# A recurrence's products in a new order, its helper operations on other engines, and the attentions' inverse row sums turned as half blocks

### Which function is being tuned?

```
def _rwkv7_step(S, inp):
    r, w, k, v, kk, b = inp
    sa = jnp.einsum('bhvk,bhk->bhv', S, kk)
    S = S * w[:, :, None, :] - sa[..., None] * b[:, :, None, :] + v[..., None] * k[:, :, None, :]
    return S, jnp.einsum('bhvk,bhk->bhv', S, r)

def _rwkv_bidir(rin, S0_f, S0_b):
    S_f, y_f = lax.scan(_rwkv7_step, S0_f, ...)
    S_b, y_b = lax.scan(_rwkv7_step, S0_b, ..., reverse=True)
    return S_f, S_b, y_f + y_b

# every attention, for a block of queries
p = jax.nn.softmax(q @ k.T + bias, axis=-1)
out = p @ v            # in the second block times silu(gate)
```

### What was edited?

In the recurrence:
- `H`, the next chunk's `x0` and `S2` stand between `x4` and `y5`; `z` goes behind the next chunk's `y1`; `tK` and `tB` stand ahead of `P0`, and `tV` ahead of `x5`.
- The first half of `G`, which needs the state alone, is made ahead of `z`, as 24 products of 64x64 blocks in place of 12 of 64x128.
- `Z` is made by VectorE, in its queue at the place of `x0`, for all chunks and no longer by GpSimd; the scaled state `Hc` is made by GpSimd and no longer by VectorE.
- The copies of `x5` are split between ScalarE and VectorE.

In the attentions VectorE makes the inverse row sums and spreads them itself, behind the first scores of a step. Where an item has more than one chunk and the last is under 512 keys wide, they are turned as two more half blocks of the last chunk's turn and copied with it by ScalarE, 128 columns more. This holds for all 80 items over the grid's queries in the second block and for 12 of the first block's 32. The other items keep the 128x128 transpose.

```diff
@@ -2550,7 +2551,7 @@
         self.vT = take(2, self.nkt * P)
         self.sems, self.start, self.ahead = sems, start, ahead
         self.p = [[take(self.width) for _ in range(2)] for _ in range(3)]
-        self.pt = [take(2 * self.width) for _ in range(2)]
+        self.pt = [take(2 * self.width + P) for _ in range(2)]
...
@@ -2635,8 +2635,17 @@
         out = []
         for g in range(self.rounds(n)):
             out += [f"m{n + 2}_{g}_{j}" for j in range(2)] if g < self.groups(n + 2) else []
+            out += [f"r{n}"] if g == 0 and self.real(n) else []
             out += [f"out{n - 1}"] if g == 0 and self.real(n - 1) else []
-        return out + ([f"nm{n + 2}"] if self.real(n + 2) else []) + ([f"r{n}"] if self.real(n) else [])
+        return out + ([f"nm{n + 2}"] if self.real(n + 2) else [])
+
+    def carries(self, n):
+        return self.groups(n) > 1 and self.chunks(n)[-1][1] < 512
+
+    def carried(self, n):
+
+        at = 1024 * (self.groups(n) - 1) + 2 * self.chunks(n)[-1][1]
+        return self.pt[n % 2][:, at:at + P]
...
-            if n >= 0:
-                if n >= 2:
-                    pool.wait_ge(E.sem, E.at(0, f"pv{n - 2}"))
-                pool.wait_ge(Dv.sem, Dv.at(0, f"r{n}"))
-                wide = self.wide_inv[:, n % 2, :].rearrange("p (j d) -> p j d", j=2)
-                pool.tensor_copy(wide, self.inv[:, 2 * (n % 2):2 * (n % 2) + 2, :].broadcast_to([P, 2, 64])).then_inc(self.s_pool.sem, 1)
...
@@ -2747,12 +2750,14 @@
             for x in range(len(src[0])):
                 c = 4 * g + x
                 for j in range(2):
-                    pe.matmul(ps[HALF[j], bank, 0:P], self.vT[:, it % 2, tiles[c] * P + 64 * j:tiles[c] * P + 64 * j + 64],
-                              src[j][x], start=(c == 0), stop=(c == len(tiles) - 1), skip_group_check=True)
+                    ins = pe.matmul(ps[HALF[j], bank, 0:P], self.vT[:, it % 2, tiles[c] * P + 64 * j:tiles[c] * P + 64 * j + 64],
+                                    src[j][x], start=(c == 0), stop=(c == len(tiles) - 1), skip_group_check=True)
+            if g == self.groups(n) - 1 and self.carries(n):
+                ins.then_inc(E.sem, 1)
 
         def factors(n):
 
-            pe.wait_ge(O.sem, O.at(0, f"w{n}"))
+            pe.wait_ge(Dv.sem, Dv.at(0, f"r{n}"))
             pe.transpose(ps[:, self.value_bank, P:2 * P], self.wide_inv[:, n % 2, :], ident).then_inc(E.sem, 1)
...
+                    if g == self.groups(n) - 1 and self.carries(n):
+                        pe.wait_ge(Dv.sem, Dv.at(0, f"r{n}"))
+                        ins = halves(out, 2 * m, self.wide_inv[:, n % 2, :])
                     ins.then_inc(E.sem, 1)
                 if g == 0 and self.real(n - 1):
                     values(n - 1, self.groups(n - 1) - 1)
-                    factors(n - 1)
+                    if not self.carries(n - 1):
+                        factors(n - 1)
...
-                        act.wait_ge(E.sem, E.at(0, f"pv{n - 2}"))
-                    copy(self.pt[n % 2][:, 1024 * g:1024 * g + 2 * w], 2 * w).then_inc(A.sem, 1)
+                        act.wait_ge(Dv.sem, Dv.at(0, f"out{n - 2}"))
+                    more = P if g == self.groups(n) - 1 and self.carries(n) else 0
+                    copy(self.pt[n % 2][:, 1024 * g:1024 * g + 2 * w + more], 2 * w + more).then_inc(A.sem, 1)
...
+                if g == 0 and self.real(n):
+                    for sem, value in self.cleared if n == 0 else ():
+                        dve.wait_ge(sem, value)
+                    dve.wait_ge(A.sem, A.at(0, f"e{n}_1"))
+                    if n >= 2:
+                        dve.wait_ge(E.sem, E.at(0, f"t{n - 2}_{self.groups(n - 2) - 1}" if self.carries(n - 2) else f"pv{n - 2}"))
+                    wide = self.wide_inv[:, n % 2, :].rearrange("p (j d) -> p j d", j=2)
+                    inv = self.inv[:, 2 * (n % 2):2 * (n % 2) + 2, :]
+                    dve.reciprocal(inv, self.sum[:, 2 * (n % 3):2 * (n % 3) + 2, :])
+                    dve.drain()
+                    dve.tensor_copy(wide, inv.broadcast_to([P, 2, 64])).then_inc(Dv.sem, 1)
                 if g == 0 and self.real(n - 1):
                     it, q, _ = self.items[n - 1]
                     bank = ps[:, self.value_bank, :]
                     dve.wait_ge(E.sem, E.at(0, f"pv{n - 1}"))
                     if n >= 3:
                         dve.wait_ge(Dv.sem, Dv.at(0, f"out{n - 3}"))
-                    rec = self.rec[:, n % 2, :]
+                    rec, factor = self.rec[:, n % 2, :], self.carried(n - 1) if self.carries(n - 1) else bank[:, P:2 * P]
                     if self.gate is not None:
                         self.wait_load(dve, it)
-                        dve.tensor_tensor(rec, bank[:, P:2 * P], self.gate[:, self.slot(it), q * P:(q + 1) * P], ALU.mult)
+                        dve.tensor_tensor(rec, factor, self.gate[:, self.slot(it), q * P:(q + 1) * P], ALU.mult)
+                        dve.drain()
+                    elif self.carries(n - 1):
+                        rec = factor
                     else:
-                        dve.tensor_copy(rec, bank[:, P:2 * P])
-                    dve.drain()
+                        dve.tensor_copy(rec, factor)
+                        dve.drain()
                     dve.tensor_tensor(self.out(it, q), bank[:, 0:P], rec, ALU.mult).then_inc(Dv.sem, 1)
...
-            if self.real(n):
-                dve.wait_ge(A.sem, A.at(0, f"e{n}_1"))
-                if n >= 2:
-                    dve.wait_ge(O.sem, O.at(0, f"w{n - 2}"))
-                dve.reciprocal(self.inv[:, 2 * (n % 2):2 * (n % 2) + 2, :], self.sum[:, 2 * (n % 3):2 * (n % 3) + 2, :]).then_inc(Dv.sem, 1)
...
+        self.turns = list(self.prod)
+        for n in range(NCH):
+            self.turns.remove(f"G@{n}")
+            self.turns.insert(self.turns.index(f"z@{n}"), f"G@{n}")
+        self.place = {p: i for i, p in enumerate(self.turns)}
+        self.copies = [p for p in self.prod if self.on_act(p)]
+        for n in range(NCH - 1):
+            self.copies.remove(f"z@{n}")
+            self.copies.insert(self.copies.index(f"xT0@{n + 1}") + 1, f"z@{n}")
...
+    def on_dve(self, p):
+
+        return p[:3] == "x5@" or not self.on_act(p)
+
     def order(self, n):
 
         inv, state, ahead, rows = 0 <= n < NCH, n > 0, n + 1 < NCH, n >= self.skip
         mine = lambda text, on=True: [f"{x}@{n}" for x in text.split()] if inv and on else []
         past = lambda text, on=True: [f"{x}@{n - 1}" for x in text.split()] if state and on else []
-        out = mine("y1 xT0") + past("G") + mine("x1 S0") + mine("RB1", rows) + mine("y2 xT1") + past("U") + mine("x2 S1 y3 xT2") + past("P0") + mine("x3")
         later = lambda text: [f"{x}@{n + 1}" for x in text.split()] if ahead else []
-        out += later("L0 L1") + mine("y4 xT3") + past("P1") + mine("x4")
-        out += mine("y5 xT4") + past("H", inv) + later("x0") + mine("RB0", rows) + mine("x5 xT5")
-        return out + mine("S2 y6 tV tK tB z")
+        out = mine("y1") + past("z") + mine("xT0") + past("G") + mine("x1 S0") + mine("RB1", rows) + mine("y2 xT1") + past("U") + mine("x2 S1")
+        out += mine("y3 xT2 tK tB") + past("P0") + mine("x3") + later("L0 L1") + mine("y4 xT3") + past("P1") + mine("x4")
+        out += past("H", inv) + later("x0") + mine("S2 y5 xT4") + mine("RB0", rows)
+        return out + mine("tV x5 xT5 y6")
...
+            if n > 0:
+                pool.wait_ge(Dv.sem, Dv.at(0, f"H@{n - 1}"))
+                pool.tensor_tensor(hex6(b["Hc"]), hex6(b["H"]), self.fc[:, n, :].unsqueeze(2).broadcast_to([P, 6, 64]), ALU.mult).then_inc(s.sem, 1)
             m = n + 1
             if m < NCH:
-                Z = flat12(b["Z"])
-                if n >= 0:
-                    pool.wait_ge(E.sem, E.at(0, f"x0@{n}"))
                 pool.wait_ge(A.sem, A.at(0, f"L1@{m}"))
-                if m:
-                    pool.tensor_tensor(Z, flat12(b[f"AT{m % 2}"]), twelve(self.c.const("negT64")), ALU.mult)
-                    pool.drain()
-                    pool.tensor_tensor(Z, Z, ident, ALU.add).then_inc(s.sem, 1)
...
+        def state_q(n):
+            st = O if n else Dv
+            pe.wait_ge(st.sem, st.at(0, f"Hc@{n}"))
+            out = start(f"G@{n}")
+            for i, (d, j) in enumerate(pairs):
+                for c, p in ((0, 0), (1, 1), (1, 0), (0, 1)):
+                    mm(out[HALF[c], p, 64 * i:64 * i + 64], head("Q", d, p, j, n)[:, HALF[c]], sq("Hc", p, 0, i),
+                       first=(i == 0), last=False)
+
         def state_g(n):
-            pe.wait_ge(Dv.sem, Dv.at(0, f"Hc@{n}"))
             pe.wait_ge(Dv.sem, Dv.at(0, f"S2@{n}"))
             pe.wait_ge(A.sem, A.at(0, f"tV@{n}"))
-            out = start(f"G@{n}")
-            for i, (d, j) in enumerate(pairs):
-                for p in range(2):
-                    mm(out[:, p, 64 * i:64 * i + 64], head("Q", d, p, j, n), sq("Hc", p, 0, i), first=(i == 0), last=False)
```

(107 more changed lines are left out.)

1 line of the change is left out of this document (removed).

### What did one profiled run look like?

The page is one execution under the profiler, slowest core; times in us unless marked ns, Lnnn a source line. Parts: engine busy times, 40 slices in busy tenths (PEclk is TensorE's granted clock), DMA queues, the critical chain, the costliest instruction groups (busy, mean ns, idle before and its releaser), DMA issues.

```text
span 4224.4 us, 86296 instructions
## 1 busy us (share of the span) xinstructions
PE 3971.7 (94%) x36672; PEld 2364.7 (56%) x36672; DVE 2271.0 (54%) x3937; ACT 1547.2 (37%) x2591; POOL 763.6 (18%) x953
## 2 busy tenths in 40 slices
PE   8999899899999999999989989899999988998998
PEld 4444875444444444555558876664454437886663
DVE  5773456687343123577544335557678653344556
ACT  2221565200000011233235556663234225556762
POOL 0001311000110000010123332240001114332240
PEclk9999999999999999999999999999999989999999
DMA  4432012344341554344443211222345442222231
GB/s 131 137 111 80 2 71 101 119 145 138 124 155 58 190 184 137 107 170 151 172 140 85 72 53 63 78 82 95 105 162 173 172 150 71 71 60 69 75 103 69
DMA packets 349565, 468.01 MB, mean 111 GB/s; under 512 B 55383, under 2 KB 252791, under 8 KB 348224
## 3 DMA queue, kind: packets, MB, share of 16 engines
q1 hardware_dynamic: 298176, 266.26, 20.5%
q0 software_dynamic: 51008, 196.23, 13.3%
HBM read 328.14 MB, written 147.86 MB: 113 GB/s over the span
## 4 chain that ended last, share of the span: by engine, by line
PE 84%; DVE 6%; ACT 4%; issue 3%; DVEq 1%; DMA 1%; POOL 0%; POOLq 0%; ACTq 0%; SPq 0%
PE psum L492 22%; PE psum L1081 13%; PE psum L708 12%; PE psum L3527 11%; PE psum L2734 5%; PE psum L2750 4%; PE psum L463 3%; PE psum L2720 3%; PE psum L3065 2%; PE psum L2037 1%; ACT arena L2796 1%; PE psum L3569 1%; ACT arena L2817 1%; PE psum L2756 1%; PE psum L433 1%
## 5 line engine op out<-in xcount | busy, mean ns | idle before, releaser
L492 PE MATMUL psum<-arena 128*128 128x512 f32 x2352 | 1030.4, 594 | 8.5 <-DVEq L222 3.6
L492 PEld LDWEIGHTS psum<-arena 128*128 128x128 f32 x2352 | 444.5, 190 | 553.5 <-issue 538.0
L3527 PE MATMUL psum<-arena 64*64 64x64 f32 (+7 forms) x16704 | 539.0, 242 | 58.2 <-issue 33.7
L1081 PE MATMUL psum<-arena 128*128 128x512 f32 x1344 | 583.4, 595 | 9.4 <-DMA arena<-w_down 3.9
L708 PE MATMUL psum<-arena 128*128 128x512 f32 x1232 | 536.7, 596 | 5.9 <-POOLq L222 3.8
L3527 PEld LDWEIGHTS psum<-arena 64*64 64x64 f32 (+2 forms) x16704 | 463.1, 142 | 128.3 <-issue 68.2
L1081 PEld LDWEIGHTS psum<-arena 128*128 128x128 f32 x1344 | 254.6, 191 | 328.3 <-issue 319.2
L708 PEld LDWEIGHTS psum<-arena 128*128 128x128 f32 x1232 | 232.6, 190 | 303.3 <-issue 293.0
L2847 DVE CUSTOM_DVE_ANT_0 arena<-psum,arena 128x512 f32<-128x512 f32 (+3 forms) x532 | 293.4, 591 | 195.1 <-PE psum L2734 189.1
L2796 ACT COPY arena<-psum 128x1024 f32<-128x1024 f32 (+3 forms) x290 | 244.9, 844 | 177.8 <-PE psum L2720 171.6
L2734 PE MATMUL psum<-arena 64*128 64x512 f32 (+3 forms) x1192 | 257.6, 524 | 13.5 <-DVE arena L2847 10.1
(11 more groups left out here) (398 smaller groups left out, 4706.4 us busy)
## 6 DMA issues: line engine op xcount, KB each, us to landing
arena<-w_in SPq DMA_DIRECT2D x86, 512.0 KB, 5.6
proj<-arena SPq DMA_DIRECT2D x172, 256.0 KB, 2.0
arena<-w_mod POOLq DMA_DIRECT2D x24, 1024.0 KB, 5.7
arena<-down_sum SPq DMA_DIRECT2D x40, 512.0 KB, 3.7
arena<-proj POOLq DMA_DIRECT2D x31, 640.0 KB, 5.2
arena<-proj SPq DMA_DIRECT2D x28, 640.0 KB, 7.0
arena<-w_down SPq DMA_DIRECT2D x30, 512.0 KB, 3.8
x_home<-arena POOLq DMA_DIRECT2D x26, 512.0 KB, 3.2
```

Source lines behind the costliest of these rows:

```text
L492: ins = pe.matmul(ps[:, b, :], L[:, k, :], R[:, k, :], start=(p in ("P1", "P5", "P6", "P7") and k == 0), stop=(k == KT // 2 - 1), skip_gro ...
L1081: ins = pe.matmul(self.bank(j, b), self.left(p, j, left, *g)[:, k - g[0], :], R[:, k - k0, :], start=(x in ("P1", "P5", "P6", "P7") and k ...
L3527: return pe.matmul(out, lhsT, rhs, start=first, stop=last, skip_group_check=not (first and last))
```

### How fast was the old version?

| | before |
|---|---|
| measured time, median of 3 | 4226.95 us |
| span of the profiled execution | 4224.4 us |
| TensorE busy | 3971.7 us (94%) |
| TensorE weight loads busy | 2364.7 us (56%) |
| VectorE busy | 2271.0 us (54%) |
| ScalarE busy | 1547.2 us (37%) |
| GpSimd busy | 763.6 us (18%) |
| recurrence, stretch 2300 to 2400 us | TensorE 95.11, VectorE 39.41, ScalarE 58.99, GpSimd 39.11 us busy, granted clock 1.00 |
| attention, stretch 2540 to 2640 us | TensorE 93.59, VectorE 52.97, ScalarE 67.35, GpSimd 25.36 us busy, granted clock 1.00 |

### What happened to the run time?

New time over old: 1.0119, so slower.

The changed kernel takes 4279.25 us (median of 5 runs, 4267.18 to 4286.32) where the kernel before takes 4226.95: the ratio is 1.0119, with a 95% interval of 1.0107 to 1.0132. It is 1.2% slower, and the time lies above the predicted range.

What follows compares the result with a forecast made beforehand. TensorE, working through a fixed order, was taken to hold both the recurrence and the attentions. 4227 us plus 21 for the recurrence less 7 for the attentions gave 4241 us, with 4202 to 4266 us in 8 of 10 cases.

Steps and rivals of the forecast that it cites:

- the net of +21 us for the recurrence: Second recurrence, ten chunks in each of two layers: gains of 18 and 8 us against a cost of 47 us.
- The wait for Z: Recurrence: TensorE waits about 2.6 us for Z behind H in VectorE's queue, 18 times, a cost of 47 us.
- The saved pause ahead of y5: Recurrence: H, x0 and S2 fill TensorE's 0.98 us pause for x4's copy, saving 18 us over 18 chunks.
- Short waits hidden by the rest of the reorder: Recurrence: splitting x5 over two engines and turning K and B ahead of P0 saves 0.4 us a chunk, 8 us.
- The attentions: All attentions: half turns and less waiting for GpSimd's spread, against 5 us for wider copies, net 7 us faster.
- 22 us less of turning where 9 us was predicted: Attentions: 92 of 122 full 128x128 turns become two overlapping half turns each, saving 0.1 us an item, 9 us.
- copies that are 128 columns wider: Attentions: an item's last copy is wider, and TensorE already waits 26.0 us for these copies; a cost of 5 us.

### Why was the prediction wrong?

The prediction said 4241 us: the recurrence 21 us slower because `x0` would wait for a `Z` that VectorE makes behind `H`, the attentions 7 us faster. The direction was right and the main cause was the one named. The step that failed is what it set beside that wait, the net of +21 us for the recurrence: it measured +66. It took the rest of the reorder for a gain of 8 us, where the reorder brought 25 us of new pauses and 6 us of waits for `x5`, and it left out what the wait for `Z` does to TensorE's clock, 12 us or more.

The main cause of the slower kernel is the place of `Z` and `x0`. With `Z` on GpSimd again and `x0` back behind `xT4`, and all else of the change kept, the kernel took 4226.9 us, 52 us less than the 4279.3 us of the change. Each of the two steps is measured: `Z` on GpSimd alone gives 35 us, `x0` moved back 17 us more. `x0` moved back with `Z` left on VectorE was not run.

Point by point:

- **The wait for Z.** Predicted 2.6 us in 18 chunks, 47 us. Measured 3.02 us in 16 chunks, 48.3 us; in each layer's first chunk, where no `H` is made, it is 0.4 us. The product was right by luck in part, fewer waits against longer ones. The wait of a single chunk was 0.4 us longer, since `Hc`, moved to GpSimd, runs at the same time. The second operation of `Z` takes 1.42 us beside `Hc` and 0.96 us in the first chunks, where there is no `Hc` on GpSimd; `Hc` takes 1.48 us beside `Z` and 0.83 us in the last chunks, where there is no `Z`.
- **What the wait brings with it.** Not in the prediction. TensorE's granted clock in the recurrences, without their first chunks, went from 1.00 to 0.96 and 0.95. Four matmuls without use, put into the wait, left `x0` as late as before, raised the clock to 0.98 and made the kernel 11.8 us faster (18 us by the recurrences of the two traces). That is the least that the clock took, since 0.98 is not yet 1.00. The Trainium skill, "TensorE: Matmul & The Clock Gate", Part 1: The HAM clock gate, says that the default state is the throttled one and that activity releases it; the run with work put into the pause agrees (0.98 in place of 0.96).
- **The saved pause ahead of y5.** Predicted 18 us. It was there in all 18 chunks before (0.98 us each) and is gone after.
- **Short waits hidden by the rest of the reorder.** Predicted 8 us of gain. This is the term that failed most. TensorE waited 9.8 us for VectorE's half of the copies of `x5`, 0.53 us a chunk, where it had waited 3.6 us for ScalarE's copies of it: 6 us more. Its pauses without a releaser did not shrink either. They were 33.7 us before, with the 18 us ahead of `y5` in them, so 16 us without those; after the change they were 40.7 us. That is 25 us more.
- **The sum of the recurrence.** The wait for Z 48.3, new pauses 25 and `x5` 6, less 18 for `y5`, are 61 us of pauses. TensorE's busy time behind each layer's first chunk grew by 13 us (536.8 to 549.9): the same order of products with `Z` on GpSimd had 528.5 us at a clock of 0.99, so by this pair of traces the lower clock added some 21 us and the order itself saved 8. The first chunk of each layer got 8.5 us shorter (33.3 to 28.0 and 31.1 to 28.0 us). That makes 66, where 66.2 was measured. Some 4 of the 8.5 us may be chance: with the attentions' part alone, and the recurrence as before, the first chunks took 29.5 and 30.7 us.
- **The attentions.** Predicted 7 us of gain, measured 13.6 us with that part alone (4216.7 against 4230.2 us for the kernel before in the same runs). TensorE's full 128x128 turns fell from 122 to 30 (40.1 to 9.9 us) and its half turns grew from 171.7 to 179.6 us, which is 22 us less of turning where 9 us was predicted. The loss that was set against this, 5 us for copies that are 128 columns wider, came out about right in the trace: TensorE's wait for them went from 26.0 to 31.5 us. A wait of 8.5 us that the prediction did not have came on top (L2753): before it multiplies by an item's values, TensorE now waits for VectorE's product of the item before, in whose queue the inverse row sums stand ahead of it. The gain was taken too small.

Where the new pauses come from is settled in part. One lies in the middle of twelve turns that wait for nothing between them, 2.74 us long, here in TensorE's timeline after the change:

```profile
2323.17 2.66 PE L3557 MATMUL psum<-arena 64*64 64x64 f32 x144 [0.53 <-DVE arena L3886]
2325.76 0.52 PE L3599 MATMUL psum<-arena 64*128 64x64 f32 x10
2329.03 0.28 PE L3599 MATMUL psum<-arena 64*128 64x64 f32 x2 [2.74 <-issue]
```

It follows 144 and, ahead of them, 72 short matmuls in 5 us, while 1.2 MB of loads of K, B and V run. The kernel before ran the same loads (1.2 MB from 2313 to 2320 us), and its pauses between `y1` and `y2` were 3.6 us in all, against 27.0 after the change; so the loads alone do not make them. Instructions come over the same DMA engines in pieces of 16 KB (297 packets, 4.87 MB after the change). With the loads issued some 8 us later the pauses went from 40.7 to 32.6 us, and the time by 6.5 us, which is not clear of the spread of the runs. That a fetch of instructions stands behind the loads would explain this part, and is not shown itself. That the tight row of short products (`x5`, `xT5`, `y6`, `y1`, the first half of `G`, `z`) explains the rest is argued from its place, and no run showed it: the first half of `G` as 12 products again was not tried. The Trainium skill, "Runtime: NRT & Kernel Launch", Instruction fetch mechanics, says that a sequencer streams its instructions in blocks of 16 KiB over a DMA queue of its own, at a cost that is mostly hidden. The size agrees with the packets here; whether the fetches are hidden in this stretch no run settles.

### What carries over to other kernels?

Moving an operation to another engine moves it into that engine's order. Look at what stands ahead of it there, and whether the engine that needs the result asks for it right behind what feeds that queue: here 2.4 us of work a chunk, moved to VectorE, which was 39% busy like GpSimd, cost 35 us, and 52 us with the product that needs it asked for earlier. Price a new pause of a busy TensorE with what it does to the granted clock as well. Then look in the trace for pauses without a releaser: a reorder that packs short products together brought 25 us of them here, for a reason that stays open.
